# Prompt attention: the score products of two sub-heads as two 64-row products of unpadded queries

## The chip, the cores and the metric

The kernel runs on one core of a Trainium2 chip. The metric is the device time of the whole program in microseconds (us), as the median of several runs. The engines named below are TensorE (PE in the profile; PEld is its weight load), VectorE (DVE), ScalarE (ACT), GpSimd (POOL) and SyncE (SP, which issues most transfers).

## The reference

One inference step of a decoder layer for a prompt of 1024 tokens and a sample group of 32 tokens. The change touches the prompt part of the differential attention. There are 4 heads; each has two sub-heads of width 64, and a value of width 128:

```python
def block(args):                       # one block of 128 queries, i = 0..7
    q_blk, i = args
    s = jnp.einsum('bqhd,bkhd->bhqk', q_blk, k) * scale
    s = jnp.where(k_pos[None, :] <= q_pos[:, None], s, -jnp.inf)
    a = _diff_weights(s, lam)          # softmax(sub-head 0) - lam * softmax(sub-head 1)
    return jnp.einsum('bhqk,bkhe->bqhe', a, v)
```

Everything is 32-bit floating point.

## The kernel before, in words

The program runs through stages: conditioning rows, q/k/v projection, the convolution branch (line 611), **prompt attention**, attention of the sample group over its cache, output projection, and a mixture of experts. Each engine has its own program; they meet at semaphores only.

In prompt attention the work is cut into 32 steps w, one for each block i = w // 4 of 128 queries and head h = w % 4. Block i looks at 128(i+1) keys, so a step of block 7 is eight times as wide as one of block 0. The queries and keys lie transposed in qT and kT: 128 partitions hold the 64 numbers of sub-head 0 and, below them, the 64 of sub-head 1. The product of one sub-head reads all 128 partitions of kT against qz, a copy of the queries that GpSimd makes (pad_queries) with the other sub-head's 64 rows zero. Its result, up to 1024 columns, goes to two PSUM banks of the sub-head (0 and 1, or 2 and 3).

A step passes through these operations:

- scores (L629): the product of one sub-head, in pieces of at most 512 columns. A 32-bit product is two matmul instructions in the trace, so L629 has 192 for 96 products.
- maxima: the diagonal mask (L1235) and the row maximum (L1238) for one sub-head, on VectorE
- exps (L922): the exponential of one sub-head, on ScalarE; each frees the banks of its sub-head
- reciprocals and ratio (L1257 to L1259), then adiff (L1264), the difference of both sub-heads, on VectorE
- transposes of adiff (L672) on TensorE, the copy of them to adT (L946) on ScalarE, and the product with the values (weighted_values, L638) on TensorE

Each engine's order is written out by hand. In step w TensorE does scores(w+1, 0), scores(w+1, 1), weighted_values(w-1), transposes(w). ScalarE does exps(w+1, 0), the copy adT(w), exps(w+1, 1). VectorE does maxima(w+1, 0), the reciprocals and adiff(w), maxima(w+1, 1). So while one sub-head's banks are in use, the product of the other can run. Once in each block TensorE also transposes the finished rows of the block before (L644), ScalarE takes their squares (L931) and copies the transposes (L936), and VectorE scales them (L1246); GpSimd takes the root between (L1555).

Of the kernel before, what the change touches and what calls it, by code (L numbers as in the profile page):

```python
# [15 lines left out]
ALU = mybir.AluOpType  # L16
# [78 lines left out]
def build(nc, consts, x_prompt, x_sample, cache_k, cache_v, state_conv, page_table, c_prompt, c_sample,  # L95
# [23 lines left out]
    with ExitStack() as ctx:  # L119
        K = 1024  # L120

        def at(name, off_bytes, shape, dt=F32):
            return nc.alloc_sbuf_tensor_at(name, shape, dt, offset=BASE + off_bytes)
# [59 lines left out]
        pexp2 = at("pexp2", O_H + 8 * K, [P, 2, SEQ])  # L183
        adiff = at("adiff", O_H + 16 * K, [P, SEQ])
        adT = at("adT", O_H + 20 * K, [P, SEQ // P, P])
        qz = [at(f"qz{i}", O_AB + 4 * K * i, [P, 2, HEADS, P]) for i in range(2)]
        ajunk = at("ajunk", O_H + 32 * K, [P, P])
        attrow = at("attrow", O_X + 34 * K, [P, AW])
        mixA = at("mixA", O_MA, [P, 4, TOK])
# [94 lines left out]
        mod_out mix_rows_in lam_in lam_exp lam_done wqkv_in x_in0 x_in1 x_in2 ssq_done rstd_done h_done hT_ps hT_sb qkv_ps  # L284
        q_done k_done v_done qT_ps kT_ps qT_sb kT_sb kv_out0 kv_out1 wcv_in0 wcv_in1 state_in state_ps state_sb_s
        cv_ps gates_sb cu_done conv_done nc_ps nc_sb nc_out ncT_done
        qz_done s_ps mask_done nmax_done exp_done adiff_done adT_ps adT_sb o_ps ssqh_done rstdh_done att_done attT_ps attT_sb
        dscore_ps page_in kseq_in0 kseq_in1 kseq_in2 vseq_in0 vseq_in1 kp_ps kp_sb qbd_done ds_ps dnew_done dmax_done dexp_done pair_done
        da_ps da_sb do_ps oT_sb ssqs_done rstds_done atts_done attsT_ps attsT_sb
        wout_in lead_done rest_done half_used sub2_rows_in mix_ps x1_done ssq2_done rstd2_done h2_done h2_out0 h2_out1 h2T_ps h2T_sb lg_ps lg_done  # L290
# [231 lines left out]
        def _(pe):  # L522
# [91 lines left out]
                    if n == 0:  # L614
                        state_transposes()

            def scores(w, u):

                i, h = divmod(w, HEADS)
                if w == 0 and u == 0:  # L620
                    pe.wait_ge(W["qz_done"], 1)
                elif h == 0 and u == 0:
                    pe.wait_ge(W["qz_done"], i + 1)
                if w >= 1:
                    pe.wait_ge(W["exp_done"], 2 * w + u - 1)
                nk = P * (i + 1)
                for a in range(0, nk, 512):
                    b = min(nk, a + 512)
                    last = mm(psum[:, 2 * u + a // 512, 0:b - a], qz[i % 2][:, u, h, :], kT[:, h, a:b], start=True, stop=True)  # L629
                last.then_inc(S["s_ps"], 1)  # L630

            def weighted_values(w):
# [16 lines left out]
            pe.wait_ge(W["state_sb_s"], 2)  # L649
            pe.wait_ge(W["v_done"], NT)  # L650
            pe.wait_ge(W["kT_sb"], NT)
            scores(0, 0)
            scores(0, 1)
            for w in range(8 * HEADS):
                i, h = divmod(w, HEADS)
                if w + 1 < 8 * HEADS:
                    scores(w + 1, 0)
                    scores(w + 1, 1)
                if w >= 1:
                    weighted_values(w - 1)  # L660
# [177 lines left out]
        def _(act):  # L838
# [76 lines left out]
            def exps(w, u):  # L915
                nk = P * (w // HEADS + 1)
                act.wait_ge(W["nmax_done"], 2 * w + u + 1)
                if w >= 2:
                    act.wait_ge(W["adiff_done"], w - 1)
                src = psum[:, 2 * u:2 * u + 2, :].rearrange("p b n -> p (b n)")[:, 0:nk]  # L920
                k = 2 * (w % 2) + u
                A(pe2[w % 2][:, u, 0:nk], src, ACT.Exp, bias=nm[:, k:k + 1], accum_out=ls[:, k:k + 1]).then_inc(S["exp_done"], 1)  # L922

# [16 lines left out]
            exps(0, 1)  # L940
            for w in range(8 * HEADS):
                i, h = divmod(w, HEADS)
                if w + 1 < 8 * HEADS:
                    exps(w + 1, 0)
                act.wait_ge(W["adT_ps"], w + 1)
                nc.scalar.copy(adT[:, 0:i + 1, :], psum[:, 4:6, :].rearrange("p b (c n) -> p (b c) n", c=4)[:, 0:i + 1, :]).then_inc(S["adT_sb"], 1)  # L946
                if w + 1 < 8 * HEADS:
                    exps(w + 1, 1)
                if w == 2:
                    act.wait_ge(W["nc_ps"], 1)  # L950
                    nc.scalar.copy(nc_row[:, :], psum[0:18, 7, :]).then_inc(S["nc_sb"], 1)
# [151 lines left out]
        def _(dve):  # L1103
# [122 lines left out]
                    TT(dst, acc, gate, ALU.mult).then_inc(S["conv_done"], 1)  # L1226


            scores = psum[:, 0:4, :].rearrange("p (s b) n -> p s (b n)", s=2)

            def maxima(w, u):
                i = w // HEADS
                dve.wait_ge(W["s_ps"], 2 * w + u + 1)
                diag = scores[:, u, P * i:P * i + P]
                TT(diag, diag, C("mask"), ALU.add).then_inc(S["mask_done"], 1)  # L1235
                dve.wait_ge(W["mask_done"], 2 * w + u + 1)
                k = 2 * (w % 2) + u
                RED(nm[:, k:k + 1], scores[:, u, 0:P * (i + 1)], AX_X, ALU.max, negate=True).then_inc(S["nmax_done"], 1)  # L1238

            def attention_rows(i):  # L1240
                dve.wait_ge(W["rstdh_done"], i + 1)
# [8 lines left out]
            maxima(0, 1)  # L1250
            for w in range(8 * HEADS):
                i, h = divmod(w, HEADS)
                if w + 1 < 8 * HEADS:
                    maxima(w + 1, 0)
                dve.wait_ge(W["exp_done"], 2 * w + 2)
                l0, l1 = ls[:, 2 * (w % 2):2 * (w % 2) + 1], ls[:, 2 * (w % 2) + 1:2 * (w % 2) + 2]
# [5 lines left out]
                nk = P * (i + 1)  # L1262
                p2 = (pexp, pexp2)[w % 2]
                STT(adiff[:, 0:nk], p2[:, 1, 0:nk], ratio, p2[:, 0, 0:nk], ALU.mult, ALU.add).then_inc(S["adiff_done"], 1)  # L1264
                if w + 1 < 8 * HEADS:
                    maxima(w + 1, 1)
                if w == 0:
# [275 lines left out]
        def _(pool):  # L1543
# [41 lines left out]
            def pad_queries(i):  # L1585

                if i >= 2:
                    pool.wait_ge(W["s_ps"], 8 * (i - 1))
                link(nc.gpsimd.tensor_copy(qz[i % 2][0:64, 0, :, :], qT[0:64, :, P * i:P * i + P]))
                nc.gpsimd.tensor_copy(qz[i % 2][64:P, 1, :, :], qT[64:P, :, P * i:P * i + P]).then_inc(S["qz_done"], 1)  # L1590
                pool.wait_ge(W["qz_done"], i + 1)

            pool.wait_ge(W["qT_sb"], NT)
            for i in range(2):
                link(nc.gpsimd.memset(qz[i][64:P, 0, :, :], 0.0))
                link(nc.gpsimd.memset(qz[i][0:64, 1, :, :], 0.0))
                pad_queries(i)

            pool.wait_ge(W["nc_sb"], 1)
            pool.dma_start(cp_out, nc_row[0:2, :]).then_inc(S["nc_out"], 16)  # L1600
            pool.dma_start(cs_out, nc_row[2:18, :]).then_inc(S["nc_out"], 16)
            for i in range(8):
                if i + 2 < 8:
                    if i >= 1:
                        pool.wait_ge(W["rstdh_done"], i)
                    pad_queries(i + 2)
# [87 lines left out]
```

## Time and profile before

| | us |
|---|---|
| three runs | 1553.16, 1553.23, 1554.63 |
| median | 1553.23 |
| span of the profiled execution, first to last instruction | 1539.1 |
| median less span (start and end, outside the instructions) | 14.1 |
| prompt attention in it, from the first L629 to the last L936 | 484.4 to 648.4 |
| its 192 matmul instructions of L629, busy | 77.7 |

A time in the trace is counted from the span's start. The profile has no separate time of that execution than its span; differences of spans are read as differences of the median.

### The profile page before, as it was taken

Reading aid. Unit: us, or ns where it says so; the run is one execution under the profiler, and the core shown is the slowest. Engines: PE = TensorE matmul, PEld = TensorE weight load, DVE = VectorE, ACT = ScalarE, POOL = GpSimd, SP = SyncE. Lnnn points to the kernel's source line nnn. Section 1 sums busy time; section 2 is a strip of 40 time slices with the busy share of each in tenths; the row PEclk is TensorE's granted clock in tenths of the full one; section 3 lists DMA queues with packets and bytes.
Section 4 is the critical chain, followed back from the end, with each engine's and each line's share of the span. In section 5 each row is a group of like instructions: output and inputs, shape, how many; then the busy total and the mean of one; then the engine's idle time right before and its main releaser. Section 6 shows DMA issues by size and latency. Waiting matters only on the chain.

```text
span 1539.1 us, 20098 instructions
## 1 busy us (share of the span) xinstructions
PE 1306.9 (85%) x5769; PEld 883.9 (57%) x5770; DVE 744.7 (48%) x1101; ACT 568.3 (37%) x786; POOL 283.7 (18%) x289
## 2 busy tenths in 40 slices
PE   4879999999997799789999899638989989899920
PEld 1334444366665466566565688426767777677720
DVE  4863232201113887511011454567865556888747
ACT  4530111000001556422232122206755546777633
POOL 0020000010000111000000011112554344554424
PEclk9989999999998999999999899758999999999965
DMA  8981200011100200077664311406875765888545
GB/s 288 367 318 32 82 28 26 16 46 42 41 0 0 84 1 1 1 233 237 193 173 126 127 41 42 183 16 247 303 269 200 272 251 218 313 303 324 216 157 184
DMA packets 84544, 230.86 MB, mean 150 GB/s; under 512 B 16101, under 2 KB 28517, under 8 KB 72165
## 3 DMA queue, kind: packets, MB, share of 16 engines
q1 hardware_dynamic: 70288, 203.80, 37.6%
q0 software_dynamic: 14192, 26.24, 4.8%
q8 instruction: 36, 0.59, 0.2%
q14 instruction: 28, 0.23, 0.1%
HBM read 220.42 MB, written 34.21 MB: 165 GB/s over the span
## 4 chain that ended last, share of the span: by engine, by line
PE 64%; DVE 10%; DMA 9%; issue 7%; ACT 5%; POOL 2%; DVEq 2%; ACTq 1%; SPq 1%; POOLq 0%
PE psum L530 19%; PE psum L583 12%; PE psum L611 11%; PE psum L690 4%; DMA xg<-h_scratch,gidx 4%; PE psum L517 4%; PE psum L705 2%; PE psum L629 2%; DMA wada<-in_w_ada_dram 2%; PE psum L638 2%; DVE xgL L1493 1%; ACT pexp L922 1%; DVEq L332 1%; PE psum L672 1%; DMA wgu<-in_w_up_dram 1%
## 5 line engine op out<-in xcount | busy, mean ns | idle before, releaser
L583 PE MATMUL psum<-wqkv,hT 128*128 128x512 f32 (+1 forms) x432 | 187.5, 594 | 0.0
L611 PE MATMUL psum<-hT,wcv 128*128 128x352 f32 x576 | 170.9, 459 | 0.0
L1485 DVE TENSOR_TENSOR wguL<-wgu,wguH 128x2048 fp32r<-128x2048 f32 x64 | 146.7, 2294 | 39.9 <-ACT wguH L1034 39.2
L530 PE MATMUL psum<-wguH,xgH 128*128 128x512 f32 x320 | 130.8, 409 | 33.0 <-DVE xgL L1493 33.0
L611 PEld LDWEIGHTS psum<-hT,wcv 128*128 128x128 f32 x576 | 109.3, 190 | 60.6
L583 PEld LDWEIGHTS psum<-wqkv,hT 128*128 128x128 f32 (+1 forms) x432 | 77.8, 182 | 103.2 <-issue 103.1
L1034 ACT CAST wguH<-wgu 128x2048 fp32r<-128x2048 f32 x64 | 120.3, 1912 | 23.5 <-issue 14.2
L530 PE MATMUL psum<-wguH,xgL 128*128 128x512 f32 x320 | 126.7, 396 | 0.0
L530 PE MATMUL psum<-wguL,xgH 128*128 128x512 f32 x320 | 126.4, 395 | 0.0
L1553 POOL TENSOR_SCALAR small<-small 128x1 f32<-128x1 f32 (+3 forms) x36 | 20.1, 559 | 508.4 <-ACT ajunk L1011 213.5
L629 PE MATMUL psum<-kT,qz 128*128 128x512 f32 (+3 forms) x192 | 77.7, 520 | 19.5 <-ACT pexp L922 18.2
L530 PEld LDWEIGHTS psum<-wguH,xgH 128*128 128x128 f32 x320 | 61.2, 191 | 50.3 <-issue 38.8
L1489 DVE TENSOR_TENSOR wdnL<-wdn,wdnH 128x2048 fp32r<-128x2048 f32 x32 | 73.2, 2287 | 15.2 <-ACT wdnH L1038 14.9
L1634 POOL DMA_INDIRECT xg<-h_scratch,gidx x40 | 70.5, 1763 | 34.7 <-POOL gidx L1631 34.7
L966 ACT COPY kTp<-psum 128x512 f32<-128x512 f32 x64 | 36.7, 585 | 106.7 <-PE psum L705 106.7
L1289 DVE TENSOR_TENSOR snew<-psum,cst 32x4 f32<-32x4 f32 x8 | 1.2, 150 | 150.6 <-PE psum L713 150.6
L1640 POOL COPY sidx<-yidx 128x1 int32 (+1 forms) x40 | 42.0, 1050 | 167.8 <-ACT yrow L1059 167.5
L690 PE MATMUL psum<-vseq,aTs 128*128 128x512 f32 x128 | 68.2, 694 | 4.1 <-DVE aTs L1305 4.1
L530 PE MATMUL psum<-wdnH,hidH 128*128 128x512 f32 x160 | 66.3, 414 | 6.1 <-issue 4.1
L1038 ACT CAST wdnH<-wdn 128x2048 fp32r<-128x2048 f32 x32 | 61.1, 1909 | 26.4 <-issue 25.6
L1206 DVE TENSOR_TENSOR cuT<-psum,cg_sb 128x352 f32<-128x352 f32 (+1 forms) x12 | 6.2, 514 | 133.6 <-ACT cg_sb L908 133.6
L517 PE MATMUL psum<-kTp,qbd 128*32 128x128 f32 x512 | 66.9, 277 | 4.4 <-ACT kTp L966 4.4
(269 smaller groups left out, 2412.1 us busy)
## 6 DMA issues: line engine op xcount, KB each, us to landing
wgu<-in_w_gate_dram SPq DMA_DIRECT2D x32, 1024.0 KB, 4.9
wgu<-in_w_up_dram SPq DMA_DIRECT2D x32, 1024.0 KB, 7.5
wdn<-in_w_down_dram SPq DMA_DIRECT2D x32, 1024.0 KB, 7.4
wada<-in_w_ada_dram SPq DMA_DIRECT2D x24, 1024.0 KB, 8.2
kseq<-in_cache_k_dram SPq DMA_DIRECT2D x64, 256.0 KB, 3.0
vseq<-in_cache_v_dram SPq DMA_DIRECT2D x64, 256.0 KB
yg<-y_scratch SPq DMA_DIRECT2D x16, 512.0 KB, 4.9
wqkv<-in_w_in_dram SPq DMA_DIRECT2D x1, 6144.0 KB, 25.3
```

The costliest lines, as they stand in the source:

```text
L517: last = nc.tensor.matmul(psum[0:32, 2 * (s % 2) + p // 4, P * (p % 4):P * (p % 4) + P], qbd[:, s, c, :], kTp[n % 2][:, c, :], start=(c == ...
L530: ins = mm(out, r32(x(c)), r32(w(c)), start=(begin and c == 0 and k == 0), stop=(end and c == chunks - 1 and k == 2))
L583: last = mm(psum[0:n, 2 + j, :], hT[:, c, P * t:P * t + n], wqkv[:, c, AW * j:AW * j + AW], start=(c == 0), stop=(c == DC - 1))
L611: last = mm(psum[:, 3 * (n % 2) + j, 0:TB], wcv[i % 2][:, c, j, :], hT[:, c, TB * tb:TB * tb + TB], start=(c == 0), stop=(c == DC - 1))
L629: last = mm(psum[:, 2 * u + a // 512, 0:b - a], qz[i % 2][:, u, h, :], kT[:, h, a:b], start=True, stop=True)
L690: last = mm(psum[:, 6, :], aTs[s % 2][:, p, :], vseq[s % 2][:, p, :], start=(s == 0 and p == 0), stop=False)
L1034: nc.scalar.copy(r32(wguH[slot][:, g, :, :]), wgu[slot][:, g, :, :]).then_inc(S["wguH_done"], 1)
L1038: nc.scalar.copy(r32(wdnH[slot][:, :, :]), wdn[slot][:, :, :]).then_inc(S["wdnH_done"], 1)
L1485: TT(r32(wguL[slot][:, g, :, :]), wgu[slot][:, g, :, :], wguH[slot][:, g, :, :], ALU.subtract).then_inc(S["wguL_done"], 1)
L1489: TT(r32(wdnL[slot][:, :, :]), wdn[slot][:, :, :], wdnH[slot][:, :, :], ALU.subtract).then_inc(S["wdnL_done"], 1)
L1634: nc.gpsimd.indirect_dma_start(xg[b][:, :], None, h2_dram, bass.IndirectOffsetOnAxis(ap=gidx[b][:, 0:1], axis=0), bounds_check=TOK - 1, oo ...
L1640: nc.gpsimd.tensor_copy(sidx[b][:, :], yidx[:, bass.ds(j, 1)]).then_inc(S["sidx_done"], 1)
```

## The change

The queries are no longer copied and padded: the qz tiles, the semaphore qz_done and GpSimd's pad_queries are gone. The two sub-heads are two products over 64 partitions each, partitions 0 to 63 and 64 to 127 of qT and kT, issued one right behind the other, piece by piece of 512 columns, with one semaphore count for the pair.

The banks and the waits change with it. In blocks 0 to 3 (at most 512 columns) each product needs one bank, so steps alternate between banks 0, 1 and banks 2, 3, and the products of step w wait only for the exponentials of step w-2. In blocks 4 to 7 the pair needs all four banks, so it waits for both exponentials of step w-1. There the order on VectorE and ScalarE also changes: maxima(w+1, 0) comes after adiff(w), and exps(w+1, 0) after the copy adT(w).

```diff
+        def score_bank(w, u):
+            return 2 * (w % 2) + u if w < 4 * HEADS else 2 * u
...
-            def scores(w, u):
+            def scores(w):
...
-                if w == 0 and u == 0:
-                    pe.wait_ge(W["qz_done"], 1)
-                elif h == 0 and u == 0:
-                    pe.wait_ge(W["qz_done"], i + 1)
                 if w >= 1:
-                    pe.wait_ge(W["exp_done"], 2 * w + u - 1)
+                    if i < 4:
+                        if w >= 2:
+                            pe.wait_ge(W["exp_done"], 2 * w - 2)
+                    else:
+                        pe.wait_ge(W["exp_done"], 2 * w)
                 nk = P * (i + 1)
                 for a in range(0, nk, 512):
                     b = min(nk, a + 512)
-                    last = mm(psum[:, 2 * u + a // 512, 0:b - a], qz[i % 2][:, u, h, :], kT[:, h, a:b], start=True, stop=True)
+                    for u in range(2):
+                        r = slice(64 * u, 64 * u + 64)
+                        last = mm(psum[:, score_bank(w, u) + a // 512, 0:b - a], qT[r, h, P * i:P * i + P], kT[r, h, a:b], start=True, stop=True)
                 last.then_inc(S["s_ps"], 1)
...
# ScalarE
-                if w + 1 < 8 * HEADS:
+                if w + 1 < 4 * HEADS:
                     exps(w + 1, 0)
                 act.wait_ge(W["adT_ps"], w + 1)
                 nc.scalar.copy(adT[:, 0:i + 1, :], psum[:, 4:6, :].rearrange("p b (c n) -> p (b c) n", c=4)[:, 0:i + 1, :]).then_inc(S["adT_sb"], 1)
+                if 4 * HEADS <= w + 1 < 8 * HEADS:
+                    exps(w + 1, 0)
                 if w + 1 < 8 * HEADS:
                     exps(w + 1, 1)
...
# VectorE
-                if w + 1 < 8 * HEADS:
+                if w + 1 < 4 * HEADS:
                     maxima(w + 1, 0)
...
                 STT(adiff[:, 0:nk], p2[:, 1, 0:nk], ratio, p2[:, 0, 0:nk], ALU.mult, ALU.add).then_inc(S["adiff_done"], 1)
+                if 4 * HEADS <= w + 1 < 8 * HEADS:
+                    maxima(w + 1, 0)
                 if w + 1 < 8 * HEADS:
                     maxima(w + 1, 1)
...
# GpSimd
-            pool.wait_ge(W["qT_sb"], NT)
-            for i in range(2):
-                link(nc.gpsimd.memset(qz[i][64:P, 0, :, :], 0.0))
-                link(nc.gpsimd.memset(qz[i][0:64, 1, :, :], 0.0))
-                pad_queries(i)
```

TensorE, in block 7, before: from the transposes of one step to those of the next. Line 629 is the product of a sub-head, 638 the values, 672 the transposes.

```order
L672 MATMUL psum<-cst,adiff 128x128 x7
L629 MATMUL psum<-kT,qz_115 128x512 [waits exp_done]
L629 MATMUL psum<-kT,qz_115 128x512
L629 MATMUL psum<-kT,qz_115 128x512 [waits exp_done]
L629 MATMUL psum<-kT,qz_115 128x512
L638 MATMUL psum<-v_sb,adT 128x128 [waits adT_sb]
L638 MATMUL psum<-v_sb,adT 128x128 x6
```

The same place of the changed kernel, where the lines are 679 for the transposes, 637 for the products and 646 for the values:

```order
L679 MATMUL psum<-cst,adiff 128x128 x7
L637 MATMUL psum<-kT,qT 128x512 [waits exp_done]
L637 MATMUL psum<-kT,qT 128x512 x3
L646 MATMUL psum<-v_sb,adT 128x128 [waits adT_sb]
L646 MATMUL psum<-v_sb,adT 128x128 x7
```

The second wait, in the middle of the four products, is gone, and the one ahead of them is for a later exponential.

ScalarE, in block 7, before: two steps, with the exponentials (L922) of a step on both sides of the copy adT (L946) of the step before.

```order
L946 COPY adT<-psum 128x1024 [waits adT_ps]
L922 ACTIVATE pexp_111,small<-psum,small 128x1024 [waits adiff_done,nmax_done]
L922 ACTIVATE pexp,small<-psum,small 128x1024 [waits adiff_done,nmax_done]
L946 COPY adT<-psum 128x1024 [waits adT_ps]
L922 ACTIVATE pexp,small<-psum,small 128x1024 [waits adiff_done,nmax_done]
```

The same place of the changed kernel:

```order
L953 COPY adT<-psum 128x1024 [waits adT_ps]
L929 ACTIVATE pexp_111,small<-psum,small 128x1024 [waits adiff_done,nmax_done] x2
L953 COPY adT<-psum 128x1024 [waits adT_ps]
L929 ACTIVATE pexp,small<-psum,small 128x1024 [waits adiff_done,nmax_done] x2
```

Both exponentials of a step now stand behind the copy.

## Rows read from the trace of the kernel before

**Rows 1.** The page's chain that ended last, shares of the span.

```profile
PE 64%; DVE 10%; DMA 9%; issue 7%; ACT 5%; POOL 2%; DVEq 2%; ACTq 1%; SPq 1%; POOLq 0%
```

**Rows 2.** Waits from 484 to 641 us: who waited for whom, total, times, longest.

```profile
ACT adT L946 <- PE psum L672: 39.4, 29, 3.0
PEld psum L629 <- ACT pexp L922: 32.9, 30, 6.2
...
DVE psum L1235 <- PE psum L629: 25.0, 26, 2.1
PE psum L629 <- ACT pexp L922: 18.2, 29, 6.0
```

**Rows 3.** Timeline, block 7: start, duration, engine, idle before and its releaser.

```profile
622.12 1.98 PE L629 MATMUL psum<-kT,qz 128*128 128x512 f32 x4 [0.49 <-ACT pexp L922]
...
623.95 1.95 PE L638 MATMUL psum<-v_sb,adT 128*128 128x128 f32 x16
...
625.73 1.04 PE L672 MATMUL psum<-cst,adiff 128*128 128x128 f32 x8
...
626.60 1.88 PE L629 MATMUL psum<-kT,qz 128*128 128x512 f32 x4
626.80 1.01 ACT L946 COPY adT<-psum 128x1024 f32<-128x1024 f32 x1 [2.34 <-PE psum L672]
...
627.71 1.12 ACT L922 ACTIVATE pexp<-psum,small 128x1024 f32<-128x1024 f32 x1
...
628.81 0.37 ACT L931 ACTIVATE ajunk<-psum,small 128x128 f32<-128x128 f32 x1
628.86 1.22 DVE L1238 TENSOR_REDUCE small<-psum 128x1 f32<-128x1024 f32 x1
...
628.98 1.98 PE L629 MATMUL psum<-kT,qz 128*128 128x512 f32 x4 [0.49 <-ACT pexp L922]
```

**Rows 4.** Timeline, block 4, the same columns.

```profile
551.92 0.77 PE L672 MATMUL psum<-cst,adiff 128*128 128x128 f32 x5
...
552.52 1.25 PE L629 MATMUL psum<-kT,qz 128*128 128x512 f32 x4
552.72 0.69 ACT L946 COPY adT<-psum 128x640 f32<-128x640 f32 x1 [1.24 <-PE psum L672]
...
553.31 0.80 ACT L922 ACTIVATE pexp<-psum,small 128x640 f32<-128x640 f32 x1
...
554.25 1.35 PE L629 MATMUL psum<-kT,qz 128*128 128x512 f32 x4 [0.49 <-ACT pexp L922]
...
555.44 1.28 PE L638 MATMUL psum<-v_sb,adT 128*128 128x128 f32 x10
...
556.55 0.71 PE L672 MATMUL psum<-cst,adiff 128*128 128x128 f32 x5
```

**Rows 5.** Timeline of VectorE: adiff of the last step of blocks 3, 4, 6 and 7.

```profile
546.82 0.75 DVE L1264 SCALAR_TENSOR_TENSOR adiff<-pexp,small 128x512 f32<-128x512 f32 x1
...
565.19 0.88 DVE L1264 SCALAR_TENSOR_TENSOR adiff<-pexp,small 128x640 f32<-128x640 f32 x1 [0.21 <-DVE small L1259]
...
610.39 1.15 DVE L1264 SCALAR_TENSOR_TENSOR adiff<-pexp,small 128x896 f32<-128x896 f32 x1
...
636.32 1.28 DVE L1264 SCALAR_TENSOR_TENSOR adiff<-pexp,small 128x1024 f32<-128x1024 f32 x1
```

**Rows 6.** Timeline of blocks 0 and 2: what VectorE waits for.

```profile
491.93 0.30 DVE L1235 TENSOR_TENSOR psum<-psum,cst 128x128 f32<-128x128 f32 x1 [0.91 <-PE psum L629]
...
521.39 0.81 PE L629 MATMUL psum<-kT,qz 128*128 128x384 f32 x2
...
522.24 0.30 DVE L1235 TENSOR_TENSOR psum<-psum,cst 128x128 f32<-128x128 f32 x1 [0.49 <-PE psum L629]
```

**Rows 7.** Timeline of TensorE and its loads, around a 4-row product.

```profile
713.70 0.19 PEld L690 LDWEIGHTS psum<-vseq,aTs 128*128 128x128 f32 x1 [0.24 <-issue]
714.13 0.19 PEld L690 LDWEIGHTS psum<-vseq,aTs 128*128 128x128 f32 x1 [0.24 <-issue]
...
715.08 1.12 PE L692 MATMUL psum<-vnew,aTs 4*128 4x512 f32 x2
716.13 1.09 PE L705 MATMUL psum<-cst,kseq 128*128 128x128 f32 x8
```

**Rows 8.** Stretches: length, busy PE PEld DVE ACT POOL, granted clock, DMA.

```profile
484.00:488.00 4.00, 0.71 (x4) 0.52 (x4) 3.86 (x6) 0.05 (x1) 0.00 (x0) 0.96 0.00 0
488.00:500.00 12.00, 7.31 (x26) 5.28 (x26) 8.40 (x35) 4.24 (x20) 0.00 (x0) 0.50 0.01 1
...
536.00:538.00 2.00, 1.02 (x9) 0.83 (x7) 1.84 (x9) 0.43 (x1) 0.00 (x0) 1.00 0.03 8
...
642.00:645.00 3.00, 0.00 (x0) 0.00 (x0) 0.00 (x0) 1.77 (x8) 0.96 (x2) 0.95 0.00 0
645.00:651.00 6.00, 3.63 (x16) 2.82 (x16) 3.33 (x7) 1.71 (x3) 0.24 (x1) 0.50 0.00 0
```

**Rows 9.** Timeline: two padding copies of GpSimd, and SyncE's first transfer of sample keys.

```profile
502.38 0.61 POOL L1589 COPY qz<-qT 64x512 f32<-64x512 f32 x1
...
503.05 0.61 POOL L1590 COPY qz<-qT 64x512 f32<-64x512 f32 x1
...
504.69 0.38 SPq L415 DMA_DIRECT2D kseq<-in_cache_k_dram  x1
```

More of the change, by code:

```diff
@@ L185, in build @@
         adT = at("adT", O_H + 20 * K, [P, SEQ // P, P])
-        qz = [at(f"qz{i}", O_AB + 4 * K * i, [P, 2, HEADS, P]) for i in range(2)]
         ajunk = at("ajunk", O_H + 32 * K, [P, P])
@@ L286, in build @@
         cv_ps gates_sb cu_done conv_done nc_ps nc_sb nc_out ncT_done
-        qz_done s_ps mask_done nmax_done exp_done adiff_done adT_ps adT_sb o_ps ssqh_done rstdh_done att_done attT_ps attT_sb
+        s_ps mask_done nmax_done exp_done adiff_done adT_ps adT_sb o_ps ssqh_done rstdh_done att_done attT_ps attT_sb
         dscore_ps page_in kseq_in0 kseq_in1 kseq_in2 vseq_in0 vseq_in1 kp_ps kp_sb qbd_done ds_ps dnew_done dmax_done dexp_done pair_done
@@ L301, in rows, with score_rows @@
             return P if t < NT - 1 else NSAMP
+        def score_bank(w, u):
+            return 2 * (w % 2) + u if w < 4 * HEADS else 2 * u
+        def score_rows(w, u, a, n):
+            b = score_bank(w, u)
+            return psum[:, b:b + (1 if w < 4 * HEADS else 2), :].rearrange("p b n -> p (b n)")[:, a:a + n]
         def mixT(c, lo, n):
@@ L651, in _ @@
             pe.wait_ge(W["kT_sb"], NT)
-            scores(0, 0)
-            scores(0, 1)
+            pe.wait_ge(W["qT_sb"], NT)
+            scores(0)
             for w in range(8 * HEADS):
@@ L656, in _ @@
                 if w + 1 < 8 * HEADS:
-                    scores(w + 1, 0)
-                    scores(w + 1, 1)
+                    scores(w + 1)
                 if w >= 1:
@@ L919, in exps @@
                     act.wait_ge(W["adiff_done"], w - 1)
-                src = psum[:, 2 * u:2 * u + 2, :].rearrange("p b n -> p (b n)")[:, 0:nk]
+                src = score_rows(w, u, 0, nk)
                 k = 2 * (w % 2) + u
@@ L1226, in _ @@
                     TT(dst, acc, gate, ALU.mult).then_inc(S["conv_done"], 1)
-            scores = psum[:, 0:4, :].rearrange("p (s b) n -> p s (b n)", s=2)
             def maxima(w, u):
                 i = w // HEADS
-                dve.wait_ge(W["s_ps"], 2 * w + u + 1)
-                diag = scores[:, u, P * i:P * i + P]
+                dve.wait_ge(W["s_ps"], w + 1)
+                diag = score_rows(w, u, P * i, P)
                 TT(diag, diag, C("mask"), ALU.add).then_inc(S["mask_done"], 1)
@@ L1237, in maxima @@
                 k = 2 * (w % 2) + u
-                RED(nm[:, k:k + 1], scores[:, u, 0:P * (i + 1)], AX_X, ALU.max, negate=True).then_inc(S["nmax_done"], 1)
+                RED(nm[:, k:k + 1], score_rows(w, u, 0, P * (i + 1)), AX_X, ALU.max, negate=True).then_inc(S["nmax_done"], 1)
             def attention_rows(i):
@@ L1582, in _ @@
                 pool.dma_start(vo, v_sb[:, t, :] if t < NT - 1 else vs_row[0:n, :]).then_inc(S[f"kv_out{t % 2}"], 16)
[L1585 to L1591, printed above, removed]
-            pool.wait_ge(W["qT_sb"], NT)
-            for i in range(2):
-                link(nc.gpsimd.memset(qz[i][64:P, 0, :, :], 0.0))
-                link(nc.gpsimd.memset(qz[i][0:64, 1, :, :], 0.0))
-                pad_queries(i)
             pool.wait_ge(W["nc_sb"], 1)
@@ L1602, in _ @@
             for i in range(8):
[L1603 to L1606, printed above, removed]
                 pool.wait_ge(W["ssqh_done"], 4 * i + 4)
```

## Prediction

> **What bounds the kernel now.** I read the page's chain first: 64% of it is TensorE's, so time taken from or given to TensorE's path shows in the end [rows 1]. Then I looked at who waits for whom inside prompt attention. The waits run round a ring: ScalarE's copy of adT waits for the transposes (39.4 us in 29 waits), the score products wait for the exponentials, the maxima for the products [rows 2]. No engine is the bound alone; what sets a step is how much of this ring is laid end to end. So I read one step of a wide block by its start times.
>
> In block 7 TensorE starts the second sub-head's product at 622.12, the values at 623.95, the transposes at 625.73 and the next step's first product at 626.60 [rows 3]. That product needs only the first sub-head's banks, and it runs while ScalarE copies adT and takes the other sub-head's exponential. TensorE then stands still for only 0.49 us until 628.98 [rows 3]. Block 4 looks the same, with 0.49 us idle in a shorter step [rows 4]. From the last adiff of block 3 to that of block 4, four steps take 565.19 - 546.82 = 18.37 us, 4.59 each; in block 7 it is 636.32 - 610.39 = 25.93 us, 6.48 each [rows 5].
>
> **What the change does in blocks 4 to 7 (16 steps).** The pair of products waits for both exponentials of the step before. Behind it on TensorE stand the values and the transposes; for the transposes waits the copy of adT, and behind that copy on ScalarE now stand both exponentials, for which the next pair waits. The ring has become one line with no work beside it. Its length in block 7, all from [rows 3]:
>
> - exponential's end to product: 627.71 + 1.12 = 628.83, to 628.98: 0.15
> - the pair of products, S: for one sub-head (four instructions) 623.95 - 622.12 = 1.83
> - values: 625.73 - 623.95 = 1.78
> - transposes, up to the copy: 626.80 - 625.73 = 1.07
> - copy, up to the exponential: 627.71 - 626.80 = 0.91
> - first exponential, up to ScalarE's next work: 628.81 - 627.71 = 1.10; second, to its end: 1.12
>
> That is 6.13 + S. VectorE's work is the shorter one: after the pair it has two masks (0.3) and two maxima (1.22), 3.1 us together, while TensorE and ScalarE need 1.78 + 1.07 + 0.91 + 1.10 = 4.86 to come to the second exponential. In block 4 the same terms are 0.14, S, 1.11, 0.80, 0.59, an exponential of about 0.80 twice, so 4.24 + S, with S = 555.44 - 554.25 = 1.19 for one sub-head [rows 4].
>
> How long is S for two sub-heads? No row of this trace has two products on different halves of the array. The lower bound is the time of one sub-head: 1.83 and 1.19. The upper bound is no overlap. The nearest row is the 4-row product of line 692: its two instructions take 716.13 - 715.08 = 1.05 us, no less than full-height ones of 512 columns, whose loads are 714.13 - 713.70 = 0.43 apart [rows 7]. So fewer rows alone make nothing shorter, and without overlap S grows by four instructions: 1.73 in block 7, 1.09 in block 4. Between them: a product is two instructions, and the second of sub-head 0 must wait for the first on the same rows. If the instructions start in program order, only neighbours of different sub-heads overlap, and a chain of eight takes the time of five: 0.43 more than the lower bound. I take this middle one for the sum.
>
> - full overlap: block 7 6.13 + 1.83 = 7.96 against 6.48, +1.48; block 4 4.24 + 1.19 = 5.43 against 4.59, +0.84; mean of the two, times 16 steps: +18.6
> - partial: +1.91 and +1.27: +25.4
> - none: +3.21 and +1.93: +41.1
>
> The Trainium skill ("TensorE: Matmul & The Clock Gate", Part 3, The mechanism) states that matmuls on different row groups run concurrently, about 4 ns apart, while they start and end in strict program order. By the first half of that sentence the first line would hold; by the second, the middle one.
>
> **Blocks 0 to 3.** Here the relaxed wait and the second set of banks could give something. In block 2 VectorE waits 0.49 us for the first product of the next step, which TensorE starts at 521.39, right behind the transposes [rows 6]. In the change the pair starts at the same place, behind the same transposes, and is counted once for both. With full overlap it is done when the first product is done now, and the wait stays; partial overlap makes it later by an instruction, none by two (0.33 us each at 384 columns: 0.81 us for two with a tail). What goes for certain is head 1's wait of 0.91 us in block 0, since its products are there before VectorE is [rows 6]. I take -1 us for full overlap, 0 for partial, +2 for none; the bounds are -8 (0.5 us in each of 16 steps) and +6.
>
> **Change of array shape.** From the last weight load of full height (714.13; its product would start some 0.43 later, at 714.56) to the first full-height instruction behind the 4-row product (716.13) are 1.57 us for three instructions that at 0.43 take 1.30. So going in and out costs 0.27 us [rows 7]. In blocks 4 to 7 going in lies in the wait for the exponential; I take 0.2 us for each of 16 steps, +3. Bounds: 0 and +9 (0.27 in all 32 steps). The Trainium skill ("TensorEngine Tiling (Array Packing)", Key Properties) states that a change of tiling mode drains TensorE, which speaks against this change; the trace agrees with a small stop.
>
> **GpSimd.** The padding copies and the clears go. They cost nothing now: no wait for them stands in the rows, as the queries are padded two blocks ahead. Without that cover each pair of copies would be 1.2 us of a block [rows 9]. What moves up behind them is the root of a finished block, which waits for ScalarE's squares anyway: 0. The first transfers of sample keys are issued from 504.69 on, during attention [rows 9], and all later ones wait for TensorE's progress, so the later stages shift as a whole and give nothing back.
>
> **The clock.** In blocks 4 to 7 TensorE now stands still from the end of the transposes to the next pair: 0.20 + 0.91 + 1.10 + 1.12 + 0.15, some 3.5 us in block 7, of a step of 8, and about 2.5 in block 4. In the trace a standstill of under 2 us around 537 left the clock at 1.00 (2.4 GHz), but after 485 and after 642 it fell to 0.50 (1.2 GHz) when TensorE had done nothing for up to 3 us, and it stayed there over 12 and 6 us of moderate work [rows 8]. So falls are to be expected in some of these steps. A step of block 7 has 1.83 + 1.78 + 0.87 = 4.5 us of TensorE work in line, up to 4.5 us longer at the lower level; I take 2 us for each fall and four falls, +8. Bounds: 0, and some 27 (1.7 in each of 16 steps).
>
> **Sum:** 25.4 + 0 + 3 + 8 = +36 on a median of 1553.2: 1589 us. The span would go from 1539.1 to 1575.
>
> **Rivals.**
> - *No overlap at all.* The 4-row product, which is no faster, speaks for nothing more than that rows alone don't count; two instructions for each product and one order speak for little overlap. 41.1 + 2 + 3 = +46, and with a few falls of the clock +54: 1599 to 1607. Chance 0.25.
> - *Full overlap, clock stays up.* 18.6 - 1 + 3 = +21: 1574. The page cited first makes the start of this case, the short standstill at 537 the other half; the falls after 485 and 642 speak against. Chance 0.15.
> - *The clock falls in most steps of blocks 4 to 7.* Partial overlap and 27 us: +55, 1608 to 1609. Twelve us at 0.50 in the first steps speak for it; the 4.5 us of solid work in each step against. Chance 0.15.
> - *Not slower:* running ahead in blocks 0 to 3. If the second set of banks lets VectorE work without a wait, blocks 0 to 3 give 8 us, and head 1's 1 us more. This decides only if the line in blocks 4 to 7 costs under 0.5 us a step, where I find at least 0.84; even S = 0 in block 7 would leave 6.13 against 6.48. Result -2 us, 1551. Chance 0.05, and 0.02 for a result within 0.2%, about what a measurement of this kernel can tell from no change.
> - *The line is shorter than worked out,* some of its terms overlapping: +4 to +14. Chance 0.05.
>
> My forecast, partial overlap with a few falls or full overlap with more, holds the remaining 0.33: 1577 to 1597. The range leaves out the two last rivals (0.12 with no change) and the upper ends of the first and third (about 0.08): 1568 to 1612. Faster 0.05, same 0.02, slower 0.93.
>
> **What would show it.** Adiff of the last steps of blocks 3 and 4 some 22 to 26 us apart instead of 18.37, of blocks 6 and 7 33 to 36 instead of 25.93. ScalarE's two exponentials back to back behind each copy of adT. TensorE idle 2.5 to 3.5 us ahead of each pair in blocks 4 to 7, put down to the exponential. The start of the values 2.3 us after the pair's start in block 7 for partial overlap, 1.8 for full, 3.6 for none. A granted clock under 1.00 between 560 and 680. The prediction is wrong if wide steps take under 6.5 us, or if the pair takes less than one product does now.

## The result and the profile after

The changed kernel takes 1589.33 us (median of 4 runs, 1583.67 to 1590.52) against 1553.2 us (4 runs, 1547.95 to 1554.63): ratio 1.0254, 95% interval 1.0208 to 1.0301. The medians differ by 36 us; by the interval the loss is 32 to 47 us. Ratios and their intervals, here and below, are estimated from the faster executions alone, as some are slower as a whole, and need not be the quotient of the two medians (here 1.0233).

One row of the front has to be read anew. The changed kernel's profiled run took 1588.41 us with a span of 1586.6, so only 1.8 us lie outside the instructions. In 17 later runs of the kernel before, too, span and time are 1.8 us apart, and the times go from 1529.2 to 1557.8 us. So most of the 14.1 us between the median of before and its profiled span lies elsewhere: the profiled execution was one of the quick ones. The two profiles are 47.5 us apart, the medians 36.

The 47.5 us of the profiles: 4.9 come ahead of attention (its first product starts at 489.3 instead of 484.4; in the experiments below, which change nothing ahead of it, at 485.0 to 489.4), -0.2 behind it, and 42.8 in it (206.8 us from first product to last copy, against 164.0). Here is the changed kernel by blocks: stretches of blocks 0 to 7, cut at each block's last adiff; length, busy time of PE, PEld, DVE, ACT, POOL, granted clock, DMA.

```profile
489.27:505.64 16.37, 7.40 (x33) 4.33 (x33) 13.00 (x43) 5.00 (x22) 0.97 (x2) 0.58 0.00 1
505.64:519.83 14.19, 11.10 (x40) 6.54 (x41) 9.97 (x37) 7.24 (x29) 1.29 (x3) 0.58 0.57 166
519.83:536.74 16.91, 13.21 (x56) 7.26 (x54) 11.56 (x38) 8.88 (x30) 1.21 (x2) 0.75 0.17 51
536.74:554.41 17.67, 12.41 (x53) 7.02 (x55) 14.45 (x44) 9.78 (x29) 1.20 (x2) 0.81 0.00 1
554.41:579.10 24.69, 15.42 (x91) 10.99 (x89) 14.91 (x38) 11.12 (x29) 1.20 (x2) 0.86 0.00 1
579.10:607.60 28.50, 17.95 (x105) 12.69 (x103) 16.60 (x38) 12.40 (x29) 1.20 (x2) 0.87 0.00 0
607.60:645.46 37.86, 26.03 (x117) 17.30 (x116) 18.20 (x38) 13.68 (x29) 1.20 (x2) 0.73 0.00 0
645.46:684.02 38.56, 27.44 (x147) 18.55 (x144) 19.80 (x38) 14.96 (x29) 1.20 (x2) 0.84 0.00 0
```

The kernel before, in the same cut for blocks 1 to 7:

```profile
501.30:514.10 12.80, 9.01 (x43) 5.64 (x42) 9.94 (x37) 7.09 (x29) 4.71 (x8) 1.00 0.57 153
514.10:528.60 14.50, 11.52 (x53) 6.90 (x53) 11.57 (x38) 8.82 (x30) 2.42 (x4) 1.00 0.27 86
528.60:546.80 18.20, 14.15 (x67) 8.59 (x68) 15.47 (x46) 10.16 (x30) 2.42 (x4) 1.00 0.00 1
546.80:565.20 18.40, 16.40 (x88) 11.19 (x87) 14.77 (x38) 11.64 (x30) 2.42 (x4) 1.00 0.00 1
565.20:586.10 20.90, 19.26 (x101) 13.22 (x101) 16.42 (x37) 12.51 (x30) 2.63 (x4) 1.00 0.00 1
586.10:610.40 24.30, 22.66 (x116) 14.94 (x115) 17.98 (x38) 14.02 (x30) 1.68 (x2) 1.00 0.00 0
610.40:636.30 25.90, 23.44 (x134) 16.33 (x133) 17.99 (x35) 14.88 (x29) 2.02 (x2) 1.00 0.00 1
```

Blocks 4 to 7 grow from 89.5 to 129.6 us, +40; blocks 0 to 3 by 2.7. One piece of work changes sides at the cut: the first maxima for block 4 now come behind block 3's last adiff. That makes block 3 some 1.1 us shorter (17.07 us in the candidate below, whose blocks 0 to 3 are those of before, against 18.20). By like work blocks 0 to 3 lose 3.9 us and blocks 4 to 7 some 39. VectorE and ScalarE do the same work as before, and TensorE's clock, 1.00 before from block 1 on, is under 1.00 in every block.

The waits say where the time is lost (whole attention, as in [rows 2]):

```profile
ACT adT L953 <- PE psum L679: 93.5, 31, 8.0
PEld psum L637 <- ACT pexp L929: 47.0, 17, 3.5
PE psum L637 <- ACT pexp L929: 42.8, 16, 3.3
DVE small L1264 <- ACT pexp L929: 42.3, 16, 4.2
```

TensorE now waits 16 times, once in each step of blocks 4 to 7, for the second exponential, 42.8 us in all. Before it was 18.2 us in 29 waits [rows 2].

One step of block 7, the answer to [rows 3] (637 is the pair, 646 the values, 679 the transposes, 953 the copy, 929 the exponentials):

```profile
656.07 1.99 PE L637 MATMUL psum<-kT,qT 64*128 64x512 f32 x8 [3.20 <-ACT pexp L929]
...
656.60 0.19 PEld L637 LDWEIGHTS psum<-kT,qT 64*128 64x128 f32 x2 [0.24 <-issue]
657.03 0.19 PEld L637 LDWEIGHTS psum<-kT,qT 64*128 64x128 f32 x2 [0.23 <-issue]
...
657.98 1.83 PE L646 MATMUL psum<-v_sb,adT 128*128 128x128 f32 x14
...
659.65 1.04 PE L679 MATMUL psum<-cst,adiff 128*128 128x128 f32 x8
...
660.72 1.01 ACT L953 COPY adT<-psum 128x1024 f32<-128x1024 f32 x1 [4.23 <-PE psum L679]
661.63 1.12 ACT L929 ACTIVATE pexp<-psum,small 128x1024 f32<-128x1024 f32 x1
...
662.73 1.11 ACT L929 ACTIVATE pexp<-psum,small 128x1024 f32<-128x1024 f32 x1
...
663.99 3.03 PE L637 MATMUL psum<-kT,qT 64*128 64x512 f32 x8 [3.31 <-ACT pexp L929]
...
666.95 2.64 PE L646 MATMUL psum<-v_sb,adT 128*128 128x128 f32 x16
```

The line is there as it was worked out, 663.99 - 656.07 = 7.92 us long, and each engine stands while the others work. The pair's eight instructions take 657.98 - 656.07 = 1.91 us, where four took 1.83 before: the two sub-heads overlap wholly. The trace shows it instruction by instruction: the eight matmuls start in four twos, at 656.07, 656.60, 657.03 and 657.46, those of a two 6 to 7 ns apart, and their weight loads come in twos as well.

The next pair takes 666.95 - 663.99 = 2.96 us for the same work, and its step takes 9.8 us. The clock fell after the standstill ahead of that pair, when TensorE was at work again:

```profile
661.00:664.00 3.00, 0.01 (x2) 0.01 (x2) 0.15 (x2) 2.94 (x5) 0.00 (x0) 1.00 0.00 0
664.00:664.50 0.50, 0.50 (x2) 0.29 (x4) 0.43 (x4) 0.00 (x0) 0.00 (x0) 1.00 0.00 0
...
665.00:668.00 3.00, 3.00 (x11) 1.40 (x8) 1.67 (x3) 0.00 (x0) 0.00 (x0) 0.50 0.00 0
...
669.00:670.00 1.00, 1.00 (x12) 1.00 (x11) 1.00 (x1) 0.00 (x0) 0.00 (x0) 1.00 0.00 0
```

So the lower level lay on most of the pair and the values, where it costs time, and was over when the transposes ran. In other steps it began a little sooner: ahead of the pair at 624.56 the granted clock was 0.82 over the last 2 us of the standstill, and 0.50 from the pair's start.

### The profile page after: what moved, and what is told of

Same layout as the page of the kernel before. It is cut to its first block, busy times and chain, and to the rows that moved or that the text cites. A ratio compares the mean times of both kernels' runs of the same rounds, so it can differ in the third digit from the quotient of the medians.

```text
span 1586.6 us, 20059 instructions
## 1 busy us (share of the span) xinstructions
PE 1318.0 (83%) x5769; PEld 888.4 (56%) x5770; DVE 746.6 (47%) x1101; ACT 568.6 (36%) x786; POOL 262.0 (17%) x269
## 4 chain that ended last, share of the span: by engine, by line
PE 67%; DVE 10%; DMA 7%; issue 6%; ACT 5%; DVEq 2%; POOL 2%; SPq 1%; ACTq 0%; POOLq 0%
PE psum L536 21%; PE psum L589 12%; PE psum L617 11%; PE psum L697 4%; PE psum L523 4%; PE psum L637 3%; DMA xg<-h_scratch,gidx 3%; PE psum L646 2%; PE psum L712 2%; ACT pexp L929 2%; DMA wada<-in_w_ada_dram 2%; DVE xgL L1502 2%; DVEq L338 1%; PE psum L679 1%; PE psum L691 1%
## 5 line engine op out<-in xcount | busy, mean ns | idle before, releaser
L637 PE MATMUL psum<-kT,qT 64*128 64x512 f32 (+3 forms) x192 | 58.0, 726 | 44.0 <-ACT pexp L929 42.8
L1625 POOL DMA_INDIRECT xg<-h_scratch,gidx x40 | 63.1, 1577 | 34.5 <-POOL gidx L1622 34.5
L536 PEld LDWEIGHTS psum<-wguH,xgL 128*128 128x128 f32 x320 | 61.1, 191 | 13.5
```

The source lines that it names most:

```text
L536: ins = mm(out, r32(x(c)), r32(w(c)), start=(begin and c == 0 and k == 0), stop=(end and c == chunks - 1 and k == 2))
L637: last = mm(psum[:, score_bank(w, u) + a // 512, 0:b - a], qT[r, h, P * i:P * i + P], kT[r, h, a:b], start=True, stop=True)
L1625: nc.gpsimd.indirect_dma_start(xg[b][:, :], None, h2_dram, bass.IndirectOffsetOnAxis(ap=gidx[b][:, 0:1], axis=0), bounds_check=TOK - 1, oo ...
```

## The experiments

The runs were made in three groups, each on another chip and beside its own runs of the kernel before. The medians of before are 1548.5 us (full-height pairs, filler in the standstill, values behind, unpadded in the old order), 1548.1 (start filler, pairs in blocks 0 to 3, filler everywhere, the candidate) and 1548.5 (the changed kernel again, the candidate without filler). No changed kernel was run in the first two groups; the comparisons with it below go by these medians of before, which agree within 0.4 us. First the changed kernel itself.

**The changed kernel again** (no edit).

> The changed kernel once more, on the chip and beside the runs of before that the experiments share, to know how much its stages vary. Both theories: 1580 to 1592 us, +2.3 to +2.8% on before; the half-height pairs at the same 1.9 us in block 7 where the clock is 1.00; blocks 4 to 7 together at 120 to 135 us, more where the granted clock is lower.

Measured: 1586.97 us, ratio 1.0295 (1.0237 to 1.0354); by the medians it is 38.5 us behind before. Attention took 206.9 us again, but blocks 4, 5, 6 and 7 took 29.3, 31.5, 30.5 and 38.5 us at clocks of 0.73, 0.79, 0.92 and 0.84. The line is the same in each profile; where the clock falls is not.

**Full-height pairs.** Does overlap help at all, and what does its lack cost?

```diff
-    mm(psum[...], qT[r, h, P * i:P * i + P], kT[r, h, a:b], start=True, stop=True)
+    mm(psum[...], qz[i % 2][:, u, h, :], kT[:, h, a:b], start=True, stop=True)
```

> The changed kernel with its order, banks and waits, but with padded queries and full-height products, so nothing of a pair can overlap. Theory A (the pair overlaps wholly in the changed kernel): the pair takes 3.6 us in block 7 instead of the 1.91 us of the changed kernel, 2.3 instead of 1.3 in block 4. The line grows by 1.1 to 1.7 us in each of 16 steps, +23 us, and if the clock behaves as in the changed kernel the program takes some 23 us longer than it. Theory B (the lower clock is the larger part of the loss): TensorE is busy for longer in each step, the clock stays up more, and this gives back up to 20 us, so that the program takes 0 to 15 us longer than the changed kernel, with a granted clock over 0.9 in blocks 4 to 7.

Measured: 1595.88 us, 1.0295 (1.0267 to 1.0322). By the medians it loses 47.4 us on before, 9 more than the changed kernel, but the two ratios are equal, so the times alone don't part them. The profiles do part them: attention took 223.2 us against 206.9, 16 more, nearly all of it in blocks 4 to 7. By the medians that is within theory B's 0 to 15 us, by the profiles just beyond it and short of theory A's 23; B's clock was too rosy (0.94, 0.95, 0.86, 0.79 in blocks 4 to 7). Where the clock was up, in block 5, a full-height pair of 768 columns took 604.27 - 601.59 = 2.68 us; in the next run, overlapped and at 1.00, it takes 583.18 - 581.69 = 1.49. In block 7 the clock fell in each pair, which took 5.2 to 6.5 us instead of 3.6. The surprise is in the narrow blocks 1 to 3:

```profile
503.25:516.93 13.68, 7.72 (x41) 5.91 (x41) 9.96 (x37) 7.17 (x29) 4.31 (x8) 1.00 0.54 164
516.93:532.75 15.82, 10.56 (x53) 7.21 (x53) 11.56 (x37) 8.92 (x30) 2.47 (x4) 1.00 0.19 61
532.75:551.28 18.53, 10.88 (x51) 6.93 (x52) 14.44 (x44) 9.79 (x29) 2.95 (x4) 1.00 0.00 1
```

Same order, same banks, clock 1.00 instead of 0.58, 0.75 and 0.81. Only the height of the products differs (and with it the padding on GpSimd). Yet these three blocks take 48.0 us here and 48.8 in the changed kernel: the higher clock and the missing overlap about cancel, so this run doesn't say what the lower clock costs there.

**Filler in the standstill.** Is the clock part of the loss?

```diff
                 last.then_inc(S["adT_ps"], 1)
+                if 4 <= i < 8:
+                    pe.wait_ge(W["attT_sb"], i - 1)
+                    for n in range(2 * i):
+                        mm(psum[:, 6 + i % 2, 384:512], kT[:, h, 0:P], kT[:, h, P:2 * P], start=True, stop=True)
```

> The changed kernel with filler products in blocks 4 to 7: behind the transposes of each step, 8 to 14 products of 128 columns go to a part of PSUM that is overwritten later; they add 1.7 to 3.0 us of TensorE work where it stood still. Nothing of the result changes. Theory B (about half of the loss is the lower clock): the granted clock of blocks 4 to 7 goes from 0.73 to 0.87 up to 1.00, the four blocks take 21 + 25 + 29 + 32 = 107 us instead of 130, and the program gets some 20 us shorter. Rival (the standstill is only a wait and the clock's price is small, or the filler delays the next pair as much as it gives): within 5 us of the changed kernel, or slower.

Measured: 1569.03 us, 1.0124 (1.0093 to 1.0156), 18 us less than the changed kernel. Its blocks 4 to 7:

```profile
549.76:575.77 26.01, 22.10 (x141) 17.69 (x141) 14.99 (x37) 11.11 (x29) 1.20 (x2) 0.85 0.00 1
575.77:601.20 25.43, 23.37 (x181) 19.40 (x179) 16.59 (x37) 12.39 (x29) 1.20 (x2) 1.00 0.00 1
601.20:630.10 28.90, 27.34 (x209) 22.52 (x207) 18.20 (x38) 13.66 (x29) 1.20 (x2) 1.00 0.00 1
630.10:662.46 32.36, 31.49 (x243) 26.20 (x240) 19.80 (x38) 14.95 (x29) 1.20 (x2) 1.00 0.00 1
```

More work on TensorE, less time. The four blocks took 112.7 us, against 107 expected: block 4 began at 0.50. At 1.00, block 7 takes 32.36 / 4 = 8.09 us a step, the line of 7.96 and a little. In block 4 the pairs start at 564.17, 569.73 and 575.28, all at 1.00 from 564 on: 5.56 and 5.55 us a step, the line of 5.43 and a little. These are the line's true prices: +4.5, +4.6 and +6.5 us in blocks 5, 6 and 7 against before, and about 4 x (5.56 - 4.59) = 3.9 in block 4.

**Values behind the transposes.** Takes the values out of the line, in blocks 4 to 7.

```diff
-        adT = at("adT", O_H + 20 * K, [P, SEQ // P, P])
+        adT = [at(f"adT{i}", O_H + (20 + 4 * i) * K, [P, SEQ // P, P]) for i in range(2)]
...
-                if w >= 1:
+                if w >= 1 and i < 4:
                     weighted_values(w - 1)
...
                 last.then_inc(S["adT_ps"], 1)
+                if i >= 4:
+                    weighted_values(w - 1)
```

> The changed kernel with one change of order in blocks 4 to 7: the product with the values of the step before comes behind the transposes instead of ahead of them, with two copies of adT so that this is free of races. Theory A (the line of a step is what costs, and the values are 1.1 to 1.8 us of it, at the higher clock): the line shrinks to about 6.3 us in block 7 and 4.7 in block 4, blocks 4 to 7 lose 22 us or more, and as the values also fill the standstill the clock falls less: 30 to 38 us shorter than the changed kernel, about the time of the kernel before. Rival (VectorE or ScalarE sets the step): 0 to 10 us shorter.

Measured: 1552.89 us, 1.0026 (1.0006 to 1.0047), 34 us less than the changed kernel; in the profiles attention is 39 us shorter (167.7 against 206.9). A step of block 7:

```profile
620.34 1.99 PE L637 MATMUL psum<-kT,qT 64*128 64x512 f32 x8 [1.63 <-ACT pexp L933]
...
622.25 1.09 PE L681 MATMUL psum<-cst,adiff 128*128 128x128 f32 x8
...
623.18 1.73 PE L646 MATMUL psum<-v_sb,adT 128*128 128x128 f32 x14
623.38 1.01 ACT L957 COPY adT<-psum 128x1024 f32<-128x1024 f32 x1 [2.62 <-PE psum L681]
...
626.68 1.99 PE L637 MATMUL psum<-kT,qT 64*128 64x512 f32 x8 [1.78 <-ACT pexp L933]
```

The copy starts 1.1 us after the transposes, the values run beside it, the standstill is 1.6 to 1.8 us and the clock is 1.00 in all four blocks (19.11, 20.68, 23.10 and 25.59 us). 6.34 us a step, as worked out. One reordering gives back both parts of the loss in blocks 4 to 7 (88.5 us, before 89.5). The pairs here are still of half height and the clock stays up; the full-height pairs kept the standstill of 3 us and the clock fell. So in the wide blocks it is the standstill that brings the clock down, not the height.

**Unpadded products in the old order.** Half height without pairs.

```diff
-    mm(psum[...], qz[i % 2][:, u, h, :], kT[:, h, a:b], start=True, stop=True)
+    mm(psum[...], qT[64 * u:64 * u + 64, h, P * i:P * i + P], kT[64 * u:64 * u + 64, h, a:b], start=True, stop=True)
```

> The kernel before with one edit: each sub-head's product reads its own 64 rows of qT and kT, no padding; order, banks and waits as before. Theory A (half-height products are not faster alone, and what cost time is the order of blocks 4 to 7): within 5 us of the kernel before; a sub-head's product in block 7 takes 1.8 to 1.95 us start to start. Rival (the change between half and full height is what costs): each step goes in and out of half height twice, 0.27 us each, up to +17 us. A side effect either way: if half-height work counts for less to the clock, the granted clock of blocks 0 to 3 falls under the 1.00 of before.

Measured: 1562.86 us, 1.0082 (1.0053 to 1.0111), 14 us more than before. Theory A's 5 us are missed; the rival's sum of +17 is close, but its cause is not. One sub-head's half-height product takes 639.33 - 637.42 = 1.91 us in block 7, no less than the whole pair does in the changed kernel: only the overlap makes half height pay. Its blocks 1 to 4 and 7:

```profile
505.90:520.78 14.88, 14.62 (x37) 7.91 (x36) 9.97 (x38) 7.12 (x29) 1.29 (x3) 0.50 0.59 182
520.78:540.83 20.05, 20.05 (x52) 11.20 (x52) 11.65 (x37) 8.87 (x30) 1.62 (x2) 0.50 0.08 25
540.83:564.05 23.22, 20.80 (x68) 12.20 (x68) 15.66 (x46) 10.15 (x30) 1.29 (x2) 0.72 0.00 1
564.05:585.42 21.37, 20.46 (x94) 13.91 (x95) 14.85 (x38) 11.62 (x30) 1.41 (x2) 0.90 0.00 1
...
632.30:658.82 26.52, 24.63 (x134) 16.23 (x134) 18.00 (x35) 14.89 (x29) 2.21 (x2) 1.00 0.00 1
```

In block 7, at 1.00, the change of height costs 26.52 - 25.90 = 0.6 us, and 2.3 us in blocks 5 to 7 together. Of the 18.8 us that attention loses in the profile 15.7 are in blocks 1 to 4, where the clock is at 0.50, 0.50, 0.72 and 0.90, though TensorE is busy for all of block 2.

**The same with filler at the start.** Is that low clock only left over from the standstill before attention?

```diff
             scores(0, 1)
+            for n in range(6):
+                mm(psum[:, 7, :], kT[:, 0, 0:P], kT[:, 0, 0:512], start=True, stop=True)
```

> The kernel before with unpadded half-height products in the old order (as in the run on that), and six filler products of full height and 512 columns while TensorE waits for the first maxima, so that attention begins at the upper clock level. Theory C (half-height products count for less to the clock, whatever level they begin at): the clock falls to 0.50 again within blocks 0 and 1 and blocks 1 to 3 take within 3 us of the 58 us of the run without filler. Rival D (the low clock is only carried over from the standstill at the start): blocks 1 to 3 run at 1.00 and take 45.5 to 48 us, and the program ends within 4 us of the kernel before.

Measured: 1559.98 us, 1.0103 (1.0046 to 1.016). Stretches of its first 32 us:

```profile
488.00:492.00 4.00, 4.00 (x13) 1.97 (x14) 3.89 (x4) 0.00 (x0) 0.00 (x0) 1.00 0.01 4
492.00:496.00 4.00, 2.71 (x9) 1.04 (x7) 3.16 (x14) 1.09 (x5) 0.00 (x0) 1.00 0.00 0
496.00:500.00 4.00, 3.38 (x9) 2.15 (x10) 3.00 (x14) 1.55 (x9) 0.00 (x0) 0.54 0.00 0
500.00:504.00 4.00, 4.00 (x14) 2.58 (x14) 1.79 (x8) 1.79 (x9) 0.00 (x0) 0.50 0.00 0
...
516.00:520.00 4.00, 4.00 (x11) 2.09 (x11) 3.27 (x12) 1.70 (x8) 1.23 (x2) 0.50 0.78 243
520.00:524.00 4.00, 4.00 (x14) 2.84 (x14) 1.63 (x6) 2.03 (x6) 0.00 (x0) 0.55 0.47 150
```

The filler brings attention in at 1.00, and then the clock falls with TensorE busy for 3.38 of 4 us and stays down for over 20 us of full work. The fall itself is no mark of half height. The candidate below has the same start filler and full-height products in blocks 0 to 3, and it falls in the same place, but comes back:

```profile
496.00:500.00 4.00, 2.70 (x11) 1.94 (x11) 3.44 (x18) 1.54 (x7) 0.00 (x0) 0.62 0.00 0
500.00:504.00 4.00, 3.71 (x15) 2.55 (x15) 1.95 (x10) 1.91 (x9) 0.00 (x0) 0.53 0.00 0
504.00:508.00 4.00, 2.45 (x11) 1.56 (x11) 3.57 (x15) 2.20 (x8) 2.25 (x4) 1.00 0.05 11
```

What goes with half height is that the clock stays down. In the changed kernel it also falls again in the narrow blocks: from 508 to 512 us it was at 0.50 with TensorE busy for 2.99 of 4 us, while the kernel before held 1.00 there with 2.90 of 4. Blocks 1 to 3 of this run took 51.8 us, between both expectations, and block 2 recovered sooner than without filler (0.90 instead of 0.50). So the low clock isn't only left over from the start, and neither forecast of the time holds.

**Pairs in blocks 0 to 3 alone**; blocks 4 to 7 padded, in the old order and with the old waits.

```diff
+                if i >= 4:
+                    for u in range(2):
+                        pe.wait_ge(W["exp_done"], 2 * w + u - 1)
...
+                            last = mm(psum[:, 2 * u + a // 512, 0:b - a], qz[i % 2][:, u, h, :], kT[:, h, a:b], start=True, stop=True)
```

> The change in blocks 0 to 3 alone (half-height pairs, alternating banks); blocks 4 to 7 as in the kernel before, with padded queries, its order and its waits. Theory A (the loss sits in the order of blocks 4 to 7): blocks 4 to 7 take 89 to 91 us as before; blocks 0 to 3 differ by what the changed kernel's profile shows there, +3 us; the program takes +1 to +5 us against the kernel before. Rival (the lower clock that half-height pairs leave behind is carried into the wide blocks): blocks 4 and 5 begin under 1.00 and the program takes 8 us or more longer than before.

Measured: 1548.21 us, 1.0009 (0.9973 to 1.0044), no difference that shows. Blocks 4 to 7 took 89.8 us at 1.00, blocks 1 to 3 50.4 against 45.5, block 0 0.6 less. The narrow half of the change costs 4.3 us in the profile; the whole can't show so little, as its interval goes from -4 to +7 us. The loss sits in blocks 4 to 7.

**Filler everywhere.** The changed kernel with both fillers (none in the last step).

> The changed kernel with filler in blocks 4 to 7 as before (not in the last step) and six filler products of 512 columns at the start of attention. Theory B (what is left of the loss with the clock up is the line alone): if the clock is 1.00 all through, block 0 takes 14, blocks 1 to 3 13 + 15 + 17, blocks 4 to 7 21 + 25 + 29 + 32 us, and the program takes +17 to +20 us against the kernel before, no more than 1569 on the scale of the run with filler in blocks 4 to 7 alone. Theory C (half-height work lets the clock fall): blocks 1 to 3 still show 0.5 to 0.8 and take some 50 us together, and the program is no more than 3 us shorter than with filler in blocks 4 to 7 alone.

Measured: 1567.8 us, 1.0103 (1.0043 to 1.0162). Blocks 5 to 7 as with the one filler (25.4, 28.9, 32.4). Blocks 1 to 3 took 48.3 us, and only block 1 was at 0.50; blocks 2 and 3 had 0.96 and 0.91. The time, 19.7 us over before, fits both theories; the clock under 1.00 is theory C's. This run doesn't decide between them.

**A candidate.** Blocks 0 to 3 as in the kernel before, blocks 4 to 7 with overlapping pairs and the values behind the transposes (ahead of them in the last step), with start filler.

```diff
-                    pe.wait_ge(W["exp_done"], 2 * w + u - 1)
+                    pe.wait_ge(W["exp_done"], 2 * w + u - 1 if i < 4 else 2 * w)
...
+                behind = i >= 4 and w + 1 < 8 * HEADS
-                if w >= 1:
+                if w >= 1 and not behind:
                     weighted_values(w - 1)
```

> A candidate: blocks 0 to 3 as in the kernel before (padded, full height), blocks 4 to 7 with overlapping half-height pairs and the values behind the transposes (but ahead of them in the last step), and six filler products at the start of attention. If the clock and the line explain everything: block 0 gets 2 to 3 us shorter, blocks 1 to 3 stay at 45.5, blocks 4 to 7 take 88 us against 89.5, the end is as before: 3 to 5 us faster than the kernel before. If the filler or the half-height pairs let the clock fall anywhere it is 0 to 5 us slower.

Measured: 1539.47 us, 0.9940 (0.9906 to 0.9973). Its attention took 161.9 us against 164.0, so the stage explains 2 us of the 9. Blocks 4 to 7 took 88.9 us, forecast 88, but block 0, forecast 2 to 3 us shorter, took 16.59 against 16.96.

**The candidate without filler.**

> The candidate (blocks 0 to 3 as before, overlapping pairs and values behind the transposes in blocks 4 to 7) without its six filler products at the start. If the gain comes from the order of blocks 4 to 7 and the full-height blocks 0 to 3: block 0 at 17 us with a clock of 0.6, all else as in the candidate, within 2 us of it (-0.3 to -0.6% on before). If it comes from the filler's effect on the clock: no faster than before, some 6 to 9 us behind the candidate.

Measured: 1544.22 us, 0.9999 (0.9969 to 1.0030). Attention took 162.8 us; block 0 16.66 us, with filler 16.59. So the filler did not shorten block 0, the two versions ran on different chips, and why one came out faster and the other not is open. Most likely to me, but not shown, is the scatter of whole executions of 10 us and more outside this stage.

## Why the prediction came out, and where it did not

The time forecast was 1589, the measured one 1589.33. That closeness is in part luck: terms missed in opposite directions, and what they should have added up to, 43 us in attention, isn't the 36 of the medians either.

- **The ring laid out as one line: right.** Worked out at 6.13 + S in block 7, 8.0 with overlap; measured 7.92 in the step above, and 8.09 on average with the clock held up; in block 4 worked out 5.43, measured 5.56. Both exponentials stand behind the copy, and the pair waits for them, as said. The run with the values moved shows it from the other side: taking 1.78 us out of the line took it to 6.34.
- **Overlap of the pair: the middle value was the wrong choice.** I took the time of five instructions for eight (S = 2.26 with the first load). Measured 1.91, the full overlap. The term "partial: +25.4" should have been "full: +18.6": with line prices of 3.9, 4.5, 4.6 and 6.5 us in blocks 4 to 7 it comes to 19.5. The step that failed is "only neighbours of different sub-heads overlap". The rule of the Trainium skill ("TensorE: Matmul & The Clock Gate", Part 3, The mechanism) on concurrent row groups agrees with the trace for two-instruction 32-bit products too (starts 6 to 7 ns apart, 1.91 us for both); what I drew from its second half, the strict order, doesn't.
- **The clock: right in kind, mis-sized.** "Four falls, +8" stood against some 39 - 19.5 = 19.5 us in blocks 4 to 7. The filler run confirms the size: 17 us in these blocks and 18 between the medians, with block 4 still at 0.85. The mean clock was 0.73 to 0.87 in these blocks, so falls were the rule. This is in part the third rival, with the full overlap of the second.
- **Change of shape: nearly nothing.** +3 was put in; S is 0.08 us over one full-height product, 1.3 us for 16 steps, and block 7 of the old order with half-height products lost 0.6 us in four steps.
- **Blocks 0 to 3: not 0 but +3.9 by like work.** That they give nothing was right (VectorE still waits for the pair). That their clock would stay low was not foreseen: the clock was looked for only where TensorE stands still. It was low because the products there are of half height, as the full-height pairs and the unpadded products in the old order show. What the low clock costs there is not shown: with it at 1.00 and no overlap the blocks took as long.
- **The scale of the sum: mistaken.** I held the profiled execution for a typical one plus 14.1 us around it. It was a quick one. In the profiles attention lost 42.8 us, 6 more than forecast (19.5 for the line, 19.5 for the clock, 3.9 for blocks 0 to 3); the medians differ by 36, and why by less is open. Blocks 6 to 7 were forecast 33 to 36 us apart and were 38.6.

## What to carry to other kernels

Ahead of pairing two small products, lay out the ring of waits of one step on paper: sharing one semaphore for both, and needing all banks at once, can turn work side by side into a line, and hardly any speed of the products pays for that: even products that took no time at all would have left 6.13 us of 6.48 a step in block 7. What stands between the transposes and the next wait on the same engine but isn't needed there, like the values here, belongs behind. And judge TensorE by granted clock beside busy time: a standstill of 3 us in each step cost more here than the shorter products gave, and products of half height kept a low clock low.

## What the runs showed of the hardware

- Two products on partitions 0 to 63 and 64 to 127, each of two instructions for 32 bits, overlap wholly: eight instructions of 512 columns in 1.91 us, four of half height alone in 1.91, four of full height in 1.83.
- TensorE's clock can stay at 0.50 while the engine is busy for 20.05 of 20.05 us, if the largest part of it is half-height products (11.75 us of these, block 2 of the old order unpadded); with full-height ones it was 1.00 at 11.52 of 14.50 us in the same block and order. Busy time doesn't tell the clock.
- Behind a standstill of 3.31 us the granted clock was still 1.00 for the first half microsecond of work, and then 0.50 from 665.0 to 668.0: the work behind a standstill can pay for it.
- The kernel before scattered from 1529.2 to 1557.8 us in one set of 17 runs. A single profile can lie 10 us or more from the median.
